# Two transformer blocks on one core: low parts ahead of updates, and TensorE adding up one norm's squares

**Profile.** How to read it: one execution, slowest core, us unless ns; L and a number is a source line. 1 busy time by engine, 2 the same in 40 slices (tenths; PEclk the granted TensorE clock), 3 DMA queues, 4 the chain that set the end, 5 groups by cost and what they waited for, 6 DMA issues and landing times. The chain is left out here.

```text
span 1453.7 us, 28394 instructions
## 1 busy us (share of the span) xinstructions
PE 1435.6 (99%) x11582; PEld 1397.1 (96%) x11582; DVE 1048.0 (72%) x1423; ACT 701.0 (48%) x910; POOL 28.9 (2%) x58
## 2 busy tenths in 40 slices
PE   9999999999999999999999999999999999999999
PEld 8999999999999999999999989999987899999999
DVE  6766779777667786667787668767887777786542
ACT  6544344355444354443454656444445766564441
POOL 0000100000000000001000000000000000000000
PEclk9999999999999999999999999999999999999999
DMA  9555745426556835547543225647832435455550
GB/s 330 221 187 188 254 167 203 174 88 261 175 181 219 291 128 204 181 181 264 183 162 114 75 88 206 229 181 244 292 135 93 172 131 219 173 192 197 202 192 30
DMA packets 42540, 269.11 MB, mean 185 GB/s; under 512 B 4768, under 2 KB 5920, under 8 KB 13520
## 3 DMA queue, kind: packets, MB, share of 16 engines
q1 hardware_dynamic: 33984, 240.31, 45.7%
q0 software_dynamic: 7312, 26.44, 5.5%
q10 hardware_dynamic: 1152, 1.05, 0.2%
HBM read 266.73 MB, written 1.05 MB: 184 GB/s over the span
## 5 line engine op out<-in xcount | busy, mean ns | idle before, releaser
L422 PE MATMUL ps<-x_hi,w_hi 128*128 128x272 f32 (+2 forms) x2040 | 590.2, 289 | 4.3 <-DVE x_lo L1471 1.7
L423 PE MATMUL ps<-x_lo,w_hi 128*128 128x272 f32 (+2 forms) x2040 | 580.6, 285 | 0.0
L424 PE MATMUL ps<-x_hi,w_lo 128*128 128x272 f32 (+2 forms) x2040 | 580.6, 285 | 0.0
L2109 ACT ACTIVATE w_hi<-raw_weights 128x2048 fp32r<-128x2048 f32 x219 | 416.7, 1912 | 287.7 <-PE ps L424 285.1
L1210 DVE TENSOR_TENSOR w_lo<-raw_weights,w_hi 128x2048 fp32r<-128x2048 f32 x193 | 439.5, 2288 | 142.6 <-ACT w_hi L2109 142.1
L422 PEld LDWEIGHTS ps<-x_hi,w_hi 128*128 128x128 f32 x2040 | 385.5, 189 | 8.1 <-DVE x_lo L1471 2.5
L423 PEld LDWEIGHTS ps<-x_lo,w_hi 128*128 128x128 f32 x2040 | 385.6, 189 | 0.7
L424 PEld LDWEIGHTS ps<-x_hi,w_lo 128*128 128x128 f32 x2040 | 385.3, 189 | 0.0
L422 PE MATMUL ps<-a_hi,w_hi 128*128 128x272 f32 x592 | 169.9, 287 | 0.0
L424 PE MATMUL ps<-a_hi,w_lo 128*128 128x272 f32 x592 | 169.9, 287 | 0.0
L423 PE MATMUL ps<-a_lo,w_hi 128*128 128x272 f32 x592 | 169.9, 287 | 0.0
(11 more groups left out here) (271 smaller groups left out, 1892.0 us busy)
## 6 DMA issues: line engine op xcount, KB each, us to landing
raw_weights<-w_units SPq DMA_DIRECT2D x226, 1024.0 KB, 4.9
mod_w<-mod_units POOLq DMA_DIRECT2D x48, 512.0 KB, 5.6
raw_weights<-w_units SPq DMA_DIRECT2D x4, 256.0 KB, 5.3
raw_weights<-w_units SPq DMA_DIRECT2D x2, 512.0 KB, 8.3
out<-h ACTq DMA_DIRECT2D x8, 128.0 KB, 1.8
h<-x_in SPq DMA_DIRECT2D x2, 272.0 KB, 4.0
h<-x_in SPq DMA_DIRECT2D x1, 544.0 KB, 6.8
tab<-tables POOLq DMA_DIRECT2D x1, 512.0 KB, 5.7
```

What stands on the lines that cost most here:

```text
L422: pe.matmul(dst, wh, hi, start=start, stop=False)
L423: pe.matmul(dst, wh, lo, start=False, stop=False)
L424: return pe.matmul(dst, wl, hi, start=False, stop=stop)
L2109: act.activation(w_hi[:, u % RING, :], raw[:, u % RING, :], ACT.Copy).then_inc(S["hi_ready"], 1)
```

**Old kernel.**

| | us |
|---|---|
| median of 3 runs | 1457.52 |
| lowest, highest | 1456.22, 1459.17 |
| the profiled execution, its own time | 1455.59 |
| its span in the profile | 1453.7 |
| TensorE matmuls busy (99% of the span) | 1435.6 |
| VectorE busy (72%) | 1048.0 |
| ScalarE busy (48%) | 701.0 |

**Computes.**

```python
def rms_norm(t, g, eps=NORM_EPS):
    t32 = t.astype(jnp.float32)
    t32 = t32 * lax.rsqrt(jnp.mean(t32 * t32, axis=-1, keepdims=True) + eps)
    return t32.astype(t.dtype) * g.astype(t.dtype)

# first block, each of 2 layers
        f = swiglu(rms_norm(h, ln_ffn1[i, 0]), ffn1_w_gu[i], ffn1_w_down[i])
        h = h + 0.5 * rms_norm(f, ln_ffn1[i, 1])
        hn = rms_norm(h, ln_mix[i, 0])
...
        h = h + rms_norm(m, ln_mix[i, 1])
        f = swiglu(rms_norm(h, ln_ffn2[i, 0]), ffn2_w_gu[i], ffn2_w_down[i])
        h = h + 0.5 * rms_norm(f, ln_ffn2[i, 1])
# second block, 1 layer
        h = rms_norm_2(x, g_mix_norm[l]) * (1.0 + sc_m) + sh_m
        proj = h @ w_in[l]
```

**Modification.** In the entries that defer the second norm and have a norm of the branch, from the third tile on, VectorE makes the low part of tile m-1 ahead of the update of tile m, and adds the square of tile m-2 behind that update; before, the addition stood ahead of the update and the low part behind it. In the entry into `w_in`, VectorE adds no squares in the second norm: TensorE multiplies each square by a column of ones as it comes and accumulates all eight in PSUM, with one or two fillers and one group of modulation sums in each gap; the fillers ahead of it are fewer, and ScalarE reuses a square's buffer when TensorE has summed it.

```diff
--- before.py
+++ after.py
@@ -299,7 +299,7 @@
             "x_hi_ready", "x_ready", "shift_ready", "act_in_ready", "a_hi_ready", "a_ready", "silu_done",
 
             "sq_ready", "sq_used", "sumsq_ready", "stats_done", "std_ready", "rstd_columns", "rstd_spread", "rstd_kept", "f_ready", "f_kept",
-            "h_ready", "scaled_ready", "head_columns", "head_spread",
+            "h_ready", "scaled_ready", "sq_summed", "head_columns", "head_spread",
 
             "silu_c_ready", "mod_first", "mod_used", "mod_psum", "mod_evicted", "lam_in", "lam_sums", "lam_exp",
 
@@ -600,6 +600,24 @@
                                     start=False, stop=True)
                 ins.then_inc(S["stats_done"], 1)
 
+            def sums_as_squared(st):
+
+                bank = st.bank(st.t0)
+                c.up("std_ready")
+                for m in range(KT):
+                    pe.wait_ge(S["sq_ready"], c.now("sq_ready") + m + 1)
+                    for n, at_token in enumerate(starts(SEQ)):
+                        ins = pe.matmul(ps[:, bank + n, 0:1], sq[:, m % 2, at_token:at_token + P], ones[:, 0:1],
+                                        start=m == 0, stop=m == KT - 1)
+                        if m < KT - 1 and n == 0:
+                            keep_busy(st, 1)
+                    ins.then_inc(S["sq_summed" if m < KT - 1 else "stats_done"], 1)
+                    if m < KT - 2:
+                        mod_sums(3, 2, range(6 + m, 7 + m))
+                    if m < KT - 1:
+                        keep_busy(st, 1)
+                c.up("sq_ready", KT)
+
             def keep_busy(st, n):
 
                 bank = st.bank(st.t0 + 3)
@@ -976,12 +994,14 @@
             k_outer(stages["down", 3], a_of[SEQ], A0["up", 3])
 
             w_in = stages["w_in"]
-            stats(stages["down", 3], w_in, filler=18)
-            for n in range(2 * MOD_PER):
+            stats(stages["down", 3], w_in, filler=2)
+            for n in range(6):
                 mod_sums(3, 2, range(n, n + 1))
-                keep_busy(stages["down", 3], 3)
-            keep_busy(stages["down", 3], 3)
-            stats(stages["down", 3], w_in, evict=False, filler=10)
+                keep_busy(stages["down", 3], 1)
+            sums_as_squared(stages["down", 3])
+            keep_busy(stages["down", 3], 5)
+            spread(SEQ, spread_bank(w_in))
+            keep_busy(stages["down", 3], 10)
 
             def small_group():
 
@@ -1443,8 +1463,17 @@
                 n_h = c.now("h_ready")
                 n_v = c.now("vec_chain")
                 deferred = shift is None
-                last = 7 if deferred else 6
+                last = 7
                 hi, lo = x_hi, x_lo
+
+                def low_part(k):
+
+                    if 0 <= k < 8:
+                        dve.wait_ge(S["x_hi_ready"], c.up("x_hi_ready"))
+                        dve.scalar_tensor_tensor(lo[:, k, 0:T], h[:, k, off:off + T], next_gain[:, k:k + 1],
+                                                 hi[:, k, 0:T].bitcast(F32), ALU.mult, ALU.subtract)\
+                           .then_inc(S["x_ready"], 1)
+
                 for m in range(8 + 2):
                     if update and m < 8 and normed:
                         if m >= 2:
@@ -1454,7 +1483,10 @@
                         dve.tensor_tensor(pair_a[:, m % 2, 0:T], f[:, m, 0:T], spread[:, 0:T], ALU.mult)\
                            .then_inc(S["vec_chain"], 1)
                         c.up("vec_chain")
-                    if m >= 2 and nx is not None:
+                    low_first = deferred and normed and m >= 2
+                    if low_first:
+                        low_part(m - 1)
+                    elif m >= 2 and nx is not None and deferred:
                         add_square(m - 2, T, last)
                     if update and m < 8:
                         if normed:
@@ -1465,21 +1497,20 @@
                             dve.wait_ge(S["tile_done"], src.t0 + m + 1)
                         dve.scalar_tensor_tensor(h[:, m, off:off + T], scaled, gain[:, m:m + 1], h[:, m, off:off + T],
                                                  ALU.mult, ALU.add).then_inc(S["h_ready"], 1)
-                    k = m - 1
-                    if 0 <= k < 8 and deferred:
-                        dve.wait_ge(S["x_hi_ready"], c.up("x_hi_ready"))
-                        dve.scalar_tensor_tensor(lo[:, k, 0:T], h[:, k, off:off + T], next_gain[:, k:k + 1],
-                                                 hi[:, k, 0:T].bitcast(F32), ALU.mult, ALU.subtract)\
-                           .then_inc(S["x_ready"], 1)
+                    if low_first:
+                        add_square(m - 2, T, last)
+                    elif deferred:
+                        low_part(m - 1)
                     if between is not None and m in between:
                         between[m]()
                 if update:
                     c.up("h_ready", 8)
                 if nx is None:
                     return
-                squares_done(last)
                 if deferred:
+                    squares_done(last)
                     return
+                c.up("sq_ready", 8)
                 low_piece(1)
                 root(T, between=lambda: low_piece(1))
                 for m in range(8 + 2):
@@ -2206,9 +2237,12 @@
                 nxt[0] = st.u0 + 25
                 gated(n, 10)
 
-            def square(m, src, T):
+            def square(m, src, T, by_tensor=False):
                 if m >= 2:
-                    act.wait_ge(S["sq_used"], c.now("sq_used") + max(1, m - 2))
+                    if by_tensor:
+                        act.wait_ge(S["sq_summed"], m - 1)
+                    else:
+                        act.wait_ge(S["sq_used"], c.now("sq_used") + max(1, m - 2))
                 act.activation(sq[:, m % 2, 0:T], src, ACT.Square).then_inc(S["sq_ready"], 1)
 
             def table(func):
@@ -2252,10 +2286,11 @@
                     if not full:
                         act.activation(hi[:, m, 0:T], h[:, m, off:off + T], ACT.Identity,
                                        scale=next_gain[:, m:m + 1]).then_inc(S["x_hi_ready"], 1)
-                    square(m, h[:, m, off:off + T], T)
+                    square(m, h[:, m, off:off + T], T, by_tensor=full)
                     if m in pieces:
                         high_piece()
-                c.up("sq_used", 5 if full else 6)
+                if not full:
+                    c.up("sq_used", 6)
                 if full:
                     root(T, bank)
                     for m in range(8):
```

**Predicted.** TensorE was taken to bound the kernel, waiting for VectorE at each change of stage. Gains of 1.35 + 0.4 + 1.4 = 3.1 us were to bring 1457.5 to 1454.4 us, range 1452.3 to 1457.6.

**After the run.** The edit hardly moved the run time (+0.44%).

| | before | the change |
|---|---|---|
| median of 5 runs, us | 1457.38 | 1465.62 |
| lowest, highest, us | 1456.22, 1459.17 | 1463.32, 1466.06 |
| ratio to before, 95% interval | | 1.0044, 1.0025 to 1.0063 |
| profiled execution, us | 1455.59 | 1465.81 |
| its span, us | 1453.7 | 1464.0 |

What follows compares the result with a forecast made beforehand.

Steps and rivals of the forecast that it cites:

- forecast to gain 1.75 us: Five deferred entries: 1.35 us at three with modulation sums first, nothing at one without, 0.4 us at one with weight pieces.
- x_lo of tile 1 comes 0.4 to 0.5 us earlier: Deferred entries: with x_lo ahead of the update, VectorE makes x_lo of tile 1 0.4 to 0.5 us earlier.
- The lead stays, as each tile keeps four operations of VectorE: Deferred entries: the following tiles keep VectorE's four operations each, so x_lo's lead stays about 0.45 us.
- The last addition ends perhaps 0.3 us later: Deferred entries: VectorE now waits for x_hi of tile 2, so the last addition ends perhaps 0.3 us later.
- The updates at the entry into `w_in` come forward by 1.07 us: Entry into w_in: without six additions, updates follow by about 0.85 instead of 1.06 us; the last comes 1.07 us forward.
- TensorE's sums there keep pace at about 0.8 us a tile, and bring the root another 0.3 us forward: Entry into w_in: TensorE's summing, about 0.8 us a tile with fillers, just keeps pace; ScalarE's root comes another 0.3 us earlier.
- The strongest way to a slower end, a longer fall of the clock at `w_in`: Entry into w_in: far fewer fillers drop the granted clock for longer, eating some 7 us: 1461.5 us; slower given 0.09.
- forecast gain of 1.4 us: Entry into w_in: earlier last update and earlier root together gain 1.4 us, and everything behind moves along.

**Why the prediction was wrong.**

The main cause of the slowdown is the new order of VectorE's operations (the low part ahead of the update, the addition behind it) in the five entries that defer the second norm. It was forecast to gain 1.75 us there and cost TensorE 5.3 us. The change was measured twice: 8.2 us slower in five runs (1465.62 beside 1457.38) and 4.4 us slower in twelve (1462.79 beside 1458.44). The profile of the second measurement is 7.7 us longer than before (1461.4 against 1453.7), and the five entries account for 5.3 us of it: 0.77, 1.01, 0.76, 1.21 and 1.57, read from the first update of h to VectorE's first copy at the end of the stage behind it (in the last one, to the reciprocal of the next norm's root). The other 2.4 us lie at the entry into `w_in`, 1.0 us ahead of VectorE's first update there and 1.4 us behind it. The first profile, 10.3 us longer than before, has the same losses at the five entries; 1.9 us more went at the start of the program, ahead of all changed code, and 1.4 us to a slower pace of TensorE's products in one stage, `down 3` (the one ahead of `w_in`), which the second profile does not show.

Runs of the parts agree. With the new order in those entries alone the kernel took 1467.8 us beside 1458.42; with TensorE's sums at the entry into `w_in` alone it took 1459.77, not clear of no change.

The largest part of the loss is one wait. The square of tile 2 needs the buffer that the first addition frees, this addition was put behind the update of tile 3, and x_hi of tile 3 stands behind that square in ScalarE's queue. When that one square was given a buffer of its own, the kernel with the new order alone fell from 1467.8 to 1462.3 us and the whole change from 1462.79 to 1460.96. VectorE's chain at the five entries, from the first update to that reciprocal, went from 6.3 us longer than before to 2.5 us longer, and TensorE's loss there from 5.3 to 1.5 us.

- **x_lo of tile 1 comes 0.4 to 0.5 us earlier: right.** It came 0.54 us earlier after the first update (2.07 us instead of 2.61).
- **The lead stays, as each tile keeps four operations of VectorE: the step that failed.** It counted VectorE's operations and not what ScalarE's squares wait for. At tile 3 VectorE waited 0.57 us for x_hi, and the lead was gone: x_lo of tile 3 came 5.75 us after the first update against 5.66 before. With the square's own buffer that wait was gone and x_lo of tile 3 came after 5.09 us, so the lead of 0.57 us was kept. That x_lo of tile 7 came 0.83 us late also holds a second wait: with no product left to do, VectorE waits for x_hi of the last tile as well (0.23 us).
- **The last addition ends perhaps 0.3 us later: too small.** The wait for x_hi of tile 2 that was counted on was there (0.24 us), but the addition ended 1.39 us later, and 0.72 us later with the square's own buffer. The row sums and the eviction of the modulation sums hang on the end of this chain, so TensorE got two new kinds of wait: 0.65 to 0.69 us for the sum of squares at each of the two entries without modulation sums, and 0.4 us for the eviction at two with them. At the third with them, into the attention, a wait for VectorE's first scaled copies out of PSUM, which stand behind that eviction, grew from 0.69 to 1.74 us. All of these remain with the buffer, 3.2 us more than before in all, and the forecast gain of 1.75 us did not come there either: the entries still lost TensorE about 1.5 us. That these waits make up what is left is read from the traces; no run takes them away alone.
- **The updates at the entry into `w_in` come forward by 1.07 us: right,** to the hundredth, in both profiles of the change (5.95 us from the first to the eighth, before 7.02).
- **TensorE's sums there keep pace at about 0.8 us a tile, and bring the root another 0.3 us forward: right at full clock only.** In the change the granted clock was at half, 1.2 instead of 2.4 GHz, for 10.2 us. The sums of a tile with their fillers then followed each other by 1.36 us, while they had kept VectorE's 0.85 us at full clock, and from the last update to the first x_lo it took 6.38 us (6.82 in the second profile) instead of 4.40. With four fillers in each gap between the sums, the modulation sums moved behind the root and the former order elsewhere, the clock was full and it took 4.08 us. In that trace the clock fell behind the moved sums instead and the gain was given back; the kernel took 1458.47 us beside 1458.42. The Trainium skill, "TensorE: Matmul & The Clock Gate", Part 1, lists two states of this clock, half and full rate; the levels agree (0.50 and 1.00 here).
- **The strongest way to a slower end, a longer fall of the clock at `w_in`: it came, and was not the main cause.** It was put at 7 us. In place of the forecast gain of 1.4 us the second profile lost 2.4 us at that entry. TensorE's sums alone cost 1.3 us in the median; in the slowest execution of that run, with the clock at half over the entire entry, 5.4 us were lost between the last update and the first x_lo.

What stays open: the new order alone lost 9.4 us, about 4 us more than the 5.3 us that its entries cost TensorE. In its profile a slower pace of TensorE's products through two stages, `up 1` and `down 1`, covers 4.6 us, but the other executions have no trace, and what sets that pace was not found.

**What to carry to other kernels.**

When an operation moves back in one engine's queue, list who waits for its result, the buffers that it frees included, and follow the queue of the engine that waits: here an addition outside the path to TensorE held up a square, and the square held up x_hi. Summing a first pair in one operation holds two buffers at once, so the first wait is longer than the steady ones (0.59 us before the change, 1.33 us with it); a third buffer for that one tile removes it. Where TensorE is to do small sums itself, read the granted clock during and behind them before counting the gain.

**What the runs showed of the hardware.**

- The granted clock fell to half (0.50) although TensorE was listed as busy in 5.38 of the 5.40 us before, with one or two fillers between single-column sums in the change. It also fell (0.53) after 4.0 us listed as all busy, in the run with 24 single-column sums in a row; one trace each.
- A stage can run at one of two paces with the same code and the clock granted in full: 342 or 355 to 356 products of 256 columns in forty microseconds of `down 3`, 319 or 327 products of 272 columns in `up 1`. The pace of `down 3` differed between two profiles of the same kernel. A slow pace held until the end of the stage, and cost 1.4 us by VectorE's first copy behind `down 3` and 4.6 us over `up 1` and `down 1`.
